# Buffers placed at multiples of 128 bytes, and the first two column tiles of the input projection multiplied inside the normalisation stage

## What was changed

A helper `placed` puts a gap in front of each SBUF buffer where that is needed for it to begin at a multiple of 128 bytes in its partition; all stages use it. In `project_in`, `w_hi` and `w_lo` are allocated ahead of the first block, and the rows of x take other places: four row tiles in `xt`, two in the halves of `w_hi` and `w_lo` that belong to column tile 1, two in parts of `hn_hi` and `hn_lo` that the first half of the rows does not use. Column tile 0 is loaded behind the first four row tiles and split inside the first block. TensorE interleaves its transposes of rows 0 to 511 with the products of column tile 0, then those of rows 512 to 1023 with the products of column tile 1 on the first rows, and multiplies both tiles by the second rows before the block ends; banks 0 to 3 hold the sums and banks 4 to 7 the transposes. The squares and scalings of row tiles 4 to 7 lie between the evacuations of the first half. Tile 2 is loaded and split in the first block too; the second block begins with the copies of z of tiles 0 and 1 and with the matmuls of tile 2.

```diff
--- before.py
+++ after.py
...
+GRAIN, LINE = 32, 128
+def next_line(nc):
+    return -(-nc.sbuf_base // LINE) * LINE
+def placed(nc, ctx, name, shape, dtype):
+    gap = next_line(nc) - -(-nc.sbuf_base // GRAIN) * GRAIN
+    if gap:
+        ctx.enter_context(nc.sbuf_tensor(f"{name}_gap", [P, gap], U8))
+    return ctx.enter_context(nc.sbuf_tensor(name, shape, dtype))
...
-        sb = lambda n, s, d=F32: ctx.enter_context(nc.sbuf_tensor(n, s, d))
+        sb = lambda n, s, d=F32: placed(nc, ctx, n, s, d)
         sem = semaphores(nc, ctx)
+        hn_hi_at = next_line(nc)
         hn_hi = sb("hn_hi", [P, KT, SEQ], F32R)
+        hn_lo_at = nc.sbuf_base
         hn_lo = sb("hn_lo", [P, KT, SEQ], F32R)
         ident = sb("ident_a", [P, P])
         g_col = sb("g_col", [P, KT])
@@ -81,22 +99,48 @@
         transposed, hi_ready, lo_ready = sem("transposed"), sem("hi_ready"), sem("lo_ready")
         half_set = sem("half_set")
         wraw = [sb("wraw0", [P, KT, P])]
+        w_hi_at = next_line(nc)
+        w_hi = sb("w_hi", [P, 2, KT, P], F32R)
+        w_lo_at = next_line(nc)
+        w_lo = sb("w_lo", [P, 2, KT, P], F32R)
         w_loaded = [sem("w_loaded0"), sem("w_loaded1")]
+        hi_split, lo_split = [sem("hi_split0"), sem("hi_split1")], [sem("lo_split0"), sem("lo_split1")]
+        z_done = [sem("z_done0"), sem("z_done1")]
+        def product(b, h, k):
+            cols = slice(h * HALF, (h + 1) * HALF)
+            nc.tensor.matmul(ps[2 * b + h][:, :], w_hi[:, b, k, :], hn_hi[:, k, cols], start=k == 0, stop=False)
+            nc.tensor.matmul(ps[2 * b + h][:, :], w_hi[:, b, k, :], hn_lo[:, k, cols], start=False, stop=False)
+            return nc.tensor.matmul(ps[2 * b + h][:, :], w_lo[:, b, k, :], hn_hi[:, k, cols], start=False, stop=k == KT - 1)
         with ExitStack() as ctx2:
-            xt = ctx2.enter_context(nc.sbuf_tensor("xt", [P, TT, D], F32))
-            junk = hn_lo[:, 0:D // HALF, HALF:]
+            xt = placed(nc, ctx2, "xt", [P, 4, D // HALF, HALF], F32)
+            quarters = lambda a: a.rearrange("p (a k) c -> p a (k c)", a=D // HALF)
+            def over(name, at, shape):
+                return nc.alloc_sbuf_tensor_at(name, shape, F32, offset=at)
+            ROWS = D // HALF * SEQ * 4
+            late = lambda name, at, i: over(name, at + i * ROWS, [P, D // HALF, SEQ])[:, :, HALF:]
+            X = ([over(f"xt_w{i}", at + KT * P * 4, [P, D // HALF, HALF])[:, :, :] for i, at in enumerate((w_hi_at, w_lo_at))]
+                 + [xt[:, i, :, :] for i in range(4)] + [late("xt_h0", hn_hi_at, 3), late("xt_h1", hn_lo_at, 3)])
+            junk, wfirst = hn_lo[:, 0:D // HALF, HALF:], late("wfirst", hn_lo_at, 1)
+            AHEAD = 3
             with nc.Block() as block:
                 @block.sync
                 def _(sp):
                     sp.dma_start(ident[:, :], ident_d).then_inc(c_loaded, 16)
                     sp.dma_start(g_col[:, :], norm_g).then_inc(c_loaded, 16)
-                    for t in range(TT):
-                        sp.dma_start(xt[:, t, :], xv[:, t, :]).then_inc(x_loaded[t], 16)
-                    sp.dma_start(wraw[0][:, :, :], w_in[0, :, :, :]).then_inc(w_loaded[0], 16)
+                    load_x = lambda t: sp.dma_start(X[t], xv[:, t, :].rearrange("p (k c) -> p k c", c=HALF)).then_inc(x_loaded[t], 16)
+                    for t in range(4):
+                        load_x(t)
+                    sp.dma_start(wfirst, quarters(w_in[0, :, :, :])).then_inc(w_loaded[0], 16)
+                    for t in range(4, TT):
+                        load_x(t)
+                    sp.dma_start(wraw[0][:, :, :], w_in[1, :, :, :]).then_inc(w_loaded[1], 16)
+                    sp.wait_ge(lo_split[1], 1)
+                    sp.dma_start(wraw[0][:, :, :], w_in[2, :, :, :]).then_inc(w_loaded[0], 16)
...
                 @block.scalar
                 def _(act):
-                    def evacuate(h):
-                        for k in range(KT):
-                            n = h * KT + k
-                            act.wait_ge(transposed, n + 1)
-                            nc.scalar.activation(hn_hi[:, k, h * HALF:(h + 1) * HALF], ps[n % 4][:, :], ACT.Copy,
-                                                 scale=g_col[:, k:k + 1]).then_inc(hi_ready, 1)
+                    def square(t):
+                        act.wait_ge(x_loaded[t], 16)
+                        if t:
+                            act.wait_ge(squared, t)
+                        nc.scalar.activation(junk, X[t], ACT.Square, accum_out=ss[:, t:t + 1]).then_inc(squared, 1)
+                    def evacuate(h, k):
+                        n = h * KT + k
+                        act.wait_ge(transposed, n + 1)
+                        nc.scalar.activation(hn_hi[:, k, h * HALF:(h + 1) * HALF], ps[4 + n % 4][:, :], ACT.Copy,
+                                             scale=g_col[:, k:k + 1]).then_inc(hi_ready, 1)
                     act.wait_ge(c_loaded, 32)
-                    for h in range(NH):
-                        for t in range(4 * h, 4 * h + 4):
-                            act.wait_ge(x_loaded[t], 16)
-                            if t:
-                                act.wait_ge(squared, t)
-                            nc.scalar.activation(junk, xt[:, t, :].rearrange("p (k c) -> p k c", c=HALF), ACT.Square, accum_out=ss[:, t:t + 1]).then_inc(squared, 1)
-                        evacuate(h)
+                    for t in range(4):
+                        square(t)
+                    act.wait_ge(w_loaded[0], 16)
+                    nc.scalar.activation(quarters(w_hi[:, 0, :, :]), wfirst, ACT.Copy).then_inc(hi_split[0], 1)
+                    for k in range(KT):
+                        evacuate(0, k)
+                        if k % 4 == 3:
+                            square(4 + k // 4)
+                    act.wait_ge(w_loaded[1], 16)
+                    nc.scalar.activation(w_hi[:, 1, :, :], wraw[0][:, :, :], ACT.Copy).then_inc(hi_split[1], 1)
+                    for k in range(KT):
+                        evacuate(1, k)
+                    act.wait_ge(w_loaded[0], 32)
+                    act.wait_ge(z_done[0], 2)
+                    nc.scalar.activation(w_hi[:, 0, :, :], wraw[0][:, :, :], ACT.Copy).then_inc(hi_split[0], 1)
                 @block.vector
                 def _(dve):
+                    def scale(t):
+                        dve.wait_ge(squared, t + 1)
+                        nc.vector.tensor_scalar(ss[:, t:t + 1], ss[:, t:t + 1], 1.0 / D, RMS_EPS, ALU.mult, ALU.add).then_inc(mean_ready, 1)
+                        dve.wait_ge(rstd_ready, t + 1)
+                        nc.vector.tensor_scalar(X[t], X[t], rstd[:, t:t + 1], None, ALU.mult).then_inc(scaled, 1)
+                    def low(h, k):
+                        n = h * KT + k
+                        dve.wait_ge(hi_ready, n + 1)
+                        nc.vector.scalar_tensor_tensor(hn_lo[:, k, h * HALF:(h + 1) * HALF], ps[4 + n % 4][:, :], g_col[:, k:k + 1],
+                                                       hn_hi[:, k, h * HALF:(h + 1) * HALF].bitcast(F32), ALU.mult, ALU.subtract).then_inc(lo_ready, 1)
                     dve.wait_ge(c_loaded, 32)
-                    for h in range(NH):
-                        for i in range(4):
-                            t = 4 * h + i
-                            dve.wait_ge(squared, t + 1)
-                            nc.vector.tensor_scalar(ss[:, t:t + 1], ss[:, t:t + 1], 1.0 / D, RMS_EPS, ALU.mult, ALU.add).then_inc(mean_ready, 1)
-                            dve.wait_ge(rstd_ready, t + 1)
-                            nc.vector.tensor_scalar(xt[:, t, :], xt[:, t, :], rstd[:, t:t + 1], None, ALU.mult).then_inc(scaled, 1)
-                        for k in range(KT):
-                            n = h * KT + k
-                            dve.wait_ge(hi_ready, n + 1)
-                            nc.vector.scalar_tensor_tensor(hn_lo[:, k, h * HALF:(h + 1) * HALF], ps[n % 4][:, :], g_col[:, k:k + 1],
-                                                           hn_hi[:, k, h * HALF:(h + 1) * HALF].bitcast(F32), ALU.mult, ALU.subtract).then_inc(lo_ready, 1)
+                    for t in range(4):
+                        scale(t)
+                    dve.wait_ge(hi_split[0], 1)
+                    nc.vector.tensor_tensor(quarters(w_lo[:, 0, :, :]), wfirst, quarters(w_hi[:, 0, :, :].bitcast(F32)), ALU.subtract).then_inc(lo_split[0], 1)
+                    for k in range(KT):
+                        low(0, k)
+                        if k % 4 == 1 and k > 4:
+                            scale(4 + k // 4 - 1)
+                    scale(TT - 1)
+                    dve.wait_ge(hi_split[1], 1)
+                    nc.vector.tensor_tensor(w_lo[:, 1, :, :], wraw[0][:, :, :], w_hi[:, 1, :, :].bitcast(F32), ALU.subtract).then_inc(lo_split[1], 1)
+                    for k in range(KT):
+                        low(1, k)
+                    dve.wait_ge(hi_split[0], 2)
```

(87 more changed lines are left out.)

## What the kernel has to compute

```python
def _rmsnorm(x, g):
    xf = x.astype(jnp.float32)
    y = xf * lax.rsqrt(jnp.mean(xf * xf, axis=-1, keepdims=True) + RMS_EPS)
    return (y * g.astype(jnp.float32)).astype(x.dtype)

def reference(...):
    h = x                                   # (1, 1024, 2048)
    for l in range(DEPTH):                  # DEPTH = 1
        hn = _rmsnorm(h, norm_mix_g[l])
        z = hn @ w_in[l]                    # (2048, 4640)
        ...                                 # RWKV-7 heads and window attention on z
        h = h + jnp.concatenate([y_rwkv, y_attn], axis=-1) @ w_out[l]
        h = h + _hier_moe(_rmsnorm(h, norm_ffn_g[l]), ...)   # 32 experts
    return _rmsnorm(h, norm_final_g)
```

## Where the time went without the edit

| | |
|---|---|
| time, median of 3 runs | 3419.59 us (3418.09 to 3420.98) |
| profiled execution | 3424.86 us, span 3423.1 us |
| mean granted TensorE clock | 0.949 of full speed |
| busy: PE / VectorE / ScalarE / GpSimd | 92% / 58% / 46% / 8% |
| DMA | 635.67 MB, 186 GB/s on average |
| first matmul of line 234, last one | 58.9 us, 888.3 us |

### One profiled run, no edit

One profiled execution on the slowest core, in us unless ns is written; L12 is line 12 of the kernel. 1 busy time (PEld: TensorE's weight loads), 2 busy tenths in 40 slices (PEclk: granted clock), 3 DMA queues, 4 the chain that ended last, 5 costly groups with the idle time before them and its releaser, 6 DMA issues. The chain is left out here.

```text
span 3423.1 us, 50242 instructions
## 1 busy us (share of the span) xinstructions
PE 3136.8 (92%) x18776; PEld 2564.9 (75%) x18776; DVE 1970.5 (58%) x2945; ACT 1584.9 (46%) x2372; POOL 267.3 (8%) x296
## 2 busy tenths in 40 slices
PE   5999999999689999999889997799999999999960
PEld 4888888888467787778678885588888888888850
DVE  4111110111468877887432424798989999898956
ACT  5111111111245554554422312488888888888851
POOL 0000000000101111100000001201011011111102
PEclk9999999999779998999999999799999999999985
DMA  3122211221312221221173423699999999999957
GB/s 141 69 74 74 74 67 61 74 74 61 97 39 61 62 62 45 55 62 29 34 282 111 179 86 123 213 376 379 394 378 385 383 381 388 384 393 385 387 201 307
DMA packets 201879, 635.67 MB, mean 186 GB/s; under 512 B 99924, under 2 KB 105172, under 8 KB 138388
## 3 DMA queue, kind: packets, MB, share of 16 engines
q1 hardware_dynamic: 192020, 600.27, 47.6%
q0 software_dynamic: 9728, 33.60, 2.5%
HBM read 585.64 MB, written 81.71 MB: 195 GB/s over the span
## 5 line engine op out<-in xcount | busy, mean ns | idle before, releaser
L2200 DVE TENSOR_TENSOR w_lo_e<-raw,w_hi_e 128x1024 fp32r<-128x1024 f32 x768 | 897.0, 1219 | 116.0 <-ACT w_hi_e L2137 112.2
L2137 ACT ACTIVATE w_hi_e<-raw 128x1024 fp32r<-128x1024 f32 x768 | 768.3, 1056 | 233.2 <-PE ps_y L2257 98.0
L218 DVE TENSOR_TENSOR w_lo<-wraw,w_hi 128x2048 fp32r<-128x2048 f32 x37 | 84.8, 2292 | 710.2 <-ACT w_hi L193 710.2
L234 PE MATMUL psA<-hn_hi,w_hi 128*128 128x512 f32 x1184 | 467.3, 395 | 6.5 <-DVE w_lo L218 6.5
L235 PE MATMUL psA<-hn_lo,w_hi 128*128 128x512 f32 x1184 | 472.9, 399 | 0.0
L236 PE MATMUL psA<-hn_hi,w_lo 128*128 128x512 f32 x1184 | 464.6, 392 | 0.0
L200 ACT ACTIVATE z_sb<-psA 128x512 f32<-128x512 f32 x74 | 44.3, 598 | 721.2 <-PE psA L236 721.2
L234 PEld LDWEIGHTS psA<-hn_hi,w_hi 128*128 128x128 f32 x1184 | 222.6, 188 | 64.6 <-DVE w_lo L218 6.7
L236 PEld LDWEIGHTS psA<-hn_hi,w_lo 128*128 128x128 f32 x1184 | 222.5, 188 | 53.3
L235 PEld LDWEIGHTS psA<-hn_lo,w_hi 128*128 128x128 f32 x1184 | 222.7, 188 | 51.1
L2255 PE MATMUL ps_y<-w_hi_e,hT_hi 128*128 128x512 f32 x512 | 213.8, 417 | 6.8 <-issue 6.8
(11 more groups left out here) (339 smaller groups left out, 5279.1 us busy)
## 6 DMA issues: line engine op xcount, KB each, us to landing
raw<-in_w_gate SPq DMA_DIRECT2D x128, 1024.0 KB, 10.8
raw<-in_w_up SPq DMA_DIRECT2D x128, 1024.0 KB, 8.9
raw<-in_w_down SPq DMA_DIRECT2D x128, 1024.0 KB, 10.3
wraw<-in_w_in SPq DMA_DIRECT2D x37, 1024.0 KB, 5.4
wo_raw<-in_w_out SPq DMA_DIRECT2D x32, 1024.0 KB, 5.1
zT<-z_sb SPq DMA_DIRECT2D x36, 512.0 KB, 3.0
y<-yk SPq DMA_DIRECT2D x8, 2048.0 KB, 15.1
z<-zT SPq DMA_DIRECT2D x24, 512.0 KB, 5.4
```

Of the source, the lines that this page charges most:

```text
L218: nc.vector.tensor_tensor(w_lo[:, b, :, :], wraw[b][:, :, :], w_hi[:, b, :, :].bitcast(F32), ALU.subtract).then_inc(lo_split[b], 1)
L234: nc.tensor.matmul(ps[2 * b + h][:, :], w_hi[:, b, k, :], hn_hi[:, k, cols], start=k == 0, stop=False)
L2137: nc.scalar.activation(hi[:, s, cols], raw[:, r, cols], ACT.Copy).then_inc(hi_set, 1)
L2200: ins = nc.vector.tensor_tensor(lo[:, s, cols], raw[:, r, cols], hi[:, s, cols].bitcast(F32), ALU.subtract)
```

## Forecast, written ahead of the run

With stages chained by barriers and TensorE busy back to back in project_in, starting column tile 2 earlier gave 3419.6 - 16 = 3403 us; the addresses' possible 23 us stayed outside the sum. The range was 3374 to 3411 us.

## On the chip

Run time went down by 1.5%.

The changed kernel took 3375.66 us (median of 4 runs, 3372.59 to 3379.60) against 3420.28 us for the kernel before: 44.6 us less by the medians; the comparison of the runs gives a ratio of 0.9854 with a 95% interval of 0.9827 to 0.9881. The forecast was a saving of 16.6 us.

The account below looks back on a forecast made before the run.

Parts of the forecast that it names:

- The overlap: Start of project_in: column tile 2 begins near 89 us instead of near 105 us, a net 16 us off the total.
- VectorE paces the first half: Start of project_in: low parts of two weight tiles and four scalings on VectorE delay column tile 1 to near 45 us.
- 16 steps of three matmuls and four transposes: project_in, before column tile 2: matmuls of 0.70 us and transposes of an estimated 0.45 us per step, 18.4 us in all.
- 96 matmuls: project_in, before column tile 2: the products on the second rows, taking 22.4 us.
- the boundary between the two blocks: project_in, before column tile 2: TensorE waits there, with the first copy of z, an estimated 3 us.
- the slow clock at the first products: project_in before the change: some 1.4 us extra at the start of the 192 matmuls of tiles 0 and 1.
- The new addresses: project_in: if w_hi's address, no multiple of 128 bytes, is the reason, 3552 matmuls gain 6.5 ns each, 23 us: 3380 us.
- the feared loss: Experts: moving their buffers slows 4608 matmuls from 0.2270 to 0.2335 us, costing 30 us: 3433 us.

## Afterwards

### Why the prediction had the right parts and too small a sum

The main cause of the measured outcome. The change saves 44.6 us, and two parts measured apart account for 40 of them; the larger by the traces is the spacing of the matmuls of `project_in`. One gap of 96 bytes ahead of w_hi in the kernel before, with the order of work untouched, took it from 3423.85 to 3402.87 us (ratio 0.9932, 0.9912 to 0.9953). The matmuls come every 0.2332 us before and every 0.2266 us after, because the 128x128 operand that TensorE loads (its weights, w_hi and w_lo) and the moving operand (hn_hi and hn_lo) now start at the same address modulo 256 bytes. The rebuilt stage without any placement took 3404.79 us (0.9940, 0.9920 to 0.9960). By the times that is 21.0 and 19.1 us, too near each other to rank; by the traces the gap ends the stage 22.6 us sooner, the rebuilding 17.1, and the whole change 40.6.

The overlap was priced about rightly, with errors in its terms that partly cancel. The forecast was 16 us from it, and the rebuilt stage alone gave 17.1. In the prediction VectorE paces the first half of the rows, so that column tile 1 starts at about 45 us and column tile 2 at about 89 us instead of 105; the trace has 44.53, 86.94 and 105.22. Between the two starts the sum had 18.4 us for 16 steps of three matmuls and four transposes, 22.4 for 96 matmuls, and 3 of idle TensorE at the boundary between the two blocks. The boundary cost only 1.1 us: the last matmul of the first block starts at 85.60 and the next at 86.94, 1.34 us where one spacing would be 0.23. The 16 steps took 63.95 - 44.53 = 19.4 us, 1.0 more than forecast: TensorE had waited 3.2 us for w_lo, its granted clock was 0.50 from 44.5 to 47 us and 0.99 from 47 to 64, and the first two steps took 3.64 us where the later ones took 1.13 each. The prediction had allowed 1.4 us for the slow clock at the first products before the change, and nothing after it. The 96 matmuls took 21.9 us, 0.5 less, at the shorter spacing.

```profile
44.50:47.00 2.50, 2.47 (x8) 2.08 (x9) 0.00 (x0) 0.00 (x0) 0.00 (x0) 0.50 0.54 138
47.00:64.00 17.00, 17.00 (x107) 14.38 (x105) 10.68 (x15) 10.31 (x15) 0.00 (x0) 0.99 0.10 42
```

The new addresses were priced rightly too, and then left out of the sum. The prediction saw that `project_in` spaced its matmuls at 0.2335 us and the experts at 0.2270 at the same clock, gave 23 us as the worth of that if the address of w_hi was the reason, and 3380 us as the time. Measured: 3088 matmuls in 720 us before and 3178 after, 6.6 ns each over 3552 matmuls, 23.4 us. The step that failed is "I can't tell whether the address of w_hi is the reason": with it the term of 23 us counted as nothing in the sum. It went into the low end of the range (3374 us, which held 3375.66) and not into the likeliest time of 3403 us. The trace of before leaned to it: `project_out` and the experts' gate and up products ran the same matmul, 128x128 weights and 512 moving columns, at 0.2267 us at full clock, all their operands at 96 modulo 256, while `project_in` (weights at 32, moving operand at 128) and the experts' down products (192 and 96, 0.234 us) had the two at different offsets; the offsets can be added up from the allocations. In `project_out` 17 matmuls lie between these two of the kernel before, which makes (2003.78 - 1999.70) / 18 = 0.2267 us:

```profile
1999.70 0.39 PE L1683 MATMUL psD<-wo_lo,y_hi 128*128 128x512 f32 x1
...
2003.78 0.39 PE L1683 MATMUL psD<-wo_lo,y_hi 128*128 128x512 f32 x1
```

The reason that the prediction named, that w_hi was at no multiple of 128 bytes, is wrong as a rule. With all operands at multiples of 128 but the weights 128 bytes further on, the matmuls went back to 0.2323 us and one execution took 3404.1 us. With weights and moving operand both 32 bytes past a multiple of 128 but equal modulo 256, they ran at 0.2266 us. In all eight kernels of this case, what decides in `project_in` is whether the weights and the moving operand start at the same address modulo 256: three kernels with equal starts are fast, and five with differences of 96, 128 or 160 are slow. Equality modulo 512 is not needed: with the gap of 96 bytes alone w_hi starts at 384 modulo 512 and hn_hi at 128, and the matmuls are fast. Two buffers that moved along, z_sb and the tiles of raw weights, do not explain it: with z_sb at 128 modulo 256 two kernels were fast and one slow, with it at 0 one fast and two slow, and with both raw tiles at 32 one was fast and two slow. Differences other than 0, 96, 128 and 160 were not run. The change makes every start a multiple of 128, which leaves two values modulo 256; in `project_in` both operands happen to get 128.

On the feared loss, that moving the experts' buffers slows them by 30 us: nothing of it came. Between 2300 and 3000 us the matmuls of the experts' gate product are spaced 0.2274 us on average before and after; their operands were at 96 and 96 modulo 256 and are now at 0 and 0. The 30 us were also too many, since 1536 of the 4608 matmuls in that sum are those of the down product, which already ran at 0.234 us.

On what the Trainium skill says of this: "TensorE: Matmul & The Clock Gate", section "Step-by-step: what each phase is for", has the weights and the moving operand read through two separate SBUF ports, so that loading weights takes nothing from the running matmul. It says nothing of the operands' addresses, and the counts of 3088 against 3178 matmuls in the same 720 us show that their relation counts; whether that arises in the reads of SBUF, and so bears on that statement, no run here shows. "SBUF — State Buffer", section "Operand start alignment", says that its rule on start addresses is one of legality and that those runs timed nothing; every start used here is legal by it, and the time differs by 0.7%.

What stays open. The stages behind `project_in` took 2524.3 us in the changed kernel's trace. In three kernels with the same placement of those stages they took 2530.4, 2529.5 and 2533.1 us, and in three without placement 2534.1 (the kernel before), 2532.9 and 2535.5. The mean gain is 5 us, less than the 9 us over which the placed ones spread; it was not isolated, and it is about as large as what the two parts leave of the 44.6 us. An estimated 2 us of it can be read from the traces: the experts' down products, whose operands start at 0 and 128 modulo 256 after the placement, are spaced 0.2326 us on average (0.2325 to 0.2327 in four kernels) where they were 0.2340 (0.2340 to 0.2341 in three), and 1536 x 1.4 ns = 2 us. Nor was it shown what in the chip makes the addresses modulo 256 count.

### What to carry to other kernels

Where PE is busy all the time at full clock, count its matmuls over a long stretch and compare stages with the same shapes: a busy share of 100% hid 3% here. If one stage is slower, compare the start addresses of TensorE's loaded operand and of its moving operand modulo 256, and shift one of them by a small unused strip until they agree; a kernel of this size gained 0.7% from 96 bytes. This was seen with fp32r operands, a weight load ahead of each matmul and 512 columns; other types and shapes were not run. Price a term that the rows already show as a difference into the likeliest case by its chance, and do not leave it to the edge of the range.

### What the runs showed of the hardware that was not expected

- With fp32r matmuls of 128x128 weights and 512 moving columns, each with its own weight load, the spacing at full clock in `project_in` was 0.2266 us where weights and moving operand started equal modulo 256 (three kernels, 3178 matmuls in 720 us in each), and more where they did not: 0.2332 us at a difference of 160 (weights less moving, modulo 256; two kernels), 0.2332 at 128 with starts of 32 and 160, 0.2341 at 96, and 0.2323 at 128 with starts of 0 and 128.
- Equal starts modulo 256 were enough at 128 and at 160, also where the starts differed modulo 512 (384 and 128); that the start itself is a multiple of 128 was neither needed nor sufficient.
- In the down-product matmuls of the experts, where each group of three goes to another PSUM bank than the last, the mean spacing between 2300 and 3000 us was 0.2340 us at starts of 192 and 96 modulo 256 (weights, moving), 0.2326 at 128 and 0, and 0.2296 at 0 and 0: equal starts were the fastest here too, and yet did not reach 0.2266.
